# Host-transposed input and seven half-size products for four forget-gate heads in a two-layer decoder kernel

## The diff under test

The host now lays the input down transposed, second tile reversed, in two halves (const_xT), and the kernel multiplies it in place by the norm's weights; the rows of x, needed for the sums of squares and later for the residual, are loaded between the pieces of the first weight matrix. The small late constants are loaded behind the query and gate weights. The forget gate's heads 4 to 7 are computed by seven products of half size, for two heads each, which use the input sums that the queries use; ScalarE copies the first product out, VectorE combines the others and makes four more sums of weight quarters. Two sums for the values' weights move to a later place in VectorE's order. Semaphore counts follow. The core of the diff (tile_sums is unchanged but for its first count):

```diff
+        def f_quarter(j, half):
+            return up_view(1)[:, 4 * j:4 * j + 4, half * T:(half + 1) * T]
+
+        def f_part(a, half):
+
+            return f_all.rearrange("p (h t) -> p h t", t=T)[:, 4 + 2 * half:6 + 2 * half, a * P:(a + 1) * P]
...
-            sp.dma_start(xs[:, 0, :], x[0, 0:P, :]).then_inc(x_in[0], 16)
-            sp.dma_start(xs[:, 1, :], c_turned).then_inc(x_in[1], 16)
...
             f_cols = cols(hg_w_in[0], 2)
-            for i, ks in enumerate((slice(0, 2), slice(2, 4), slice(4, KD))):
+            for i in range(4):
+                ks = slice(2 * i, 2 * i + 2)
+                if i < 2:
+                    half = slice(4 * i, 4 * i + 4)
+                    sp.dma_start(xT[:, half, :], c_xT[:, half, :]).then_inc(x_in[i], 16)
+                else:
+                    if i == 2:
+                        sp.dma_start(xs[:], c_rows.rearrange("(a p) n -> p a n", p=P)).then_inc(x_natural, 16)
                 sp.dma_start(up_view(MIX0)[:, ks, :], f_cols[:, ks, :])\
-                  .then_inc(part_in[i] if i < 2 else loaded[MIX0 % RING], 16)
+                  .then_inc(part_in[i] if i < 3 else loaded[MIX0 % RING], 16)
             load(MIX0 + 1, up_view(1), cols(hg_w_in[0], 3))
             sp.dma_start(rbw, rel_bias).then_inc(rb_in, 16)
             sp.dma_start(bucket, c_bucket).then_inc(rb_in, 16)
             sp.dma_start(future, c_future).then_inc(rb_in, 16)
-            sp.dma_start(masks, c_masks).then_inc(late_in, 16)
-            sp.dma_start(late[:], c_late).then_inc(late_in, 16)
             for c, j in enumerate((0, 1, 6, 7, 4, 5)):
+                if c == 4:
+                    sp.dma_start(masks, c_masks).then_inc(late_in, 16)
+                    sp.dma_start(late[:], c_late).then_inc(late_in, 16)
                 load(MIX0 + 2 + c, up_view(MIX0 + 2 + c), cols(hg_w_in[0], j))
-            sp.wait_ge(nt_done, 4)
-            sp.wait_ge(ms_ready, 2)
-            sp.dma_start(xs[:], c_rows.rearrange("(a p) n -> p a n", p=P)).then_inc(x_natural, 16)
             for j in range(2):
                 load(MIX0 + 8 + j, rows_view(chunk(MIX0 + 8 + j)), row_half(hg_w_out[0], j))
...
                         if x != split:
+                            if layer == 0 and x == 3:
+                                sp.wait_ge(sums_ready, 19)
...
+            act.wait_ge(setup, 1)
+            act.copy(mark[:, 6:7], ones[:, 0:1])
             act.wait_ge(first_in, 16)
-            for a in range(TT):
-                transposed(2 * a + 2, a, 4 + 2 * a, [(xT, 0)])
             act.wait_ge(x_in[1], 16)
+            for j in range(4, KD):
+                i = act.activation(xT[:, j, :], xT[:, j, :], ACT.Copy, scale=wcol[:, 0, j:j + 1])
+                if j % 2:
+                    i.then_inc(hT_act, 1)
+            act.wait_ge(x_natural, 16)
             act.activation(squares[:, 1, :], xs[:, 1, :], ACT.Square, accum_out=ms[:, 1:2]).then_inc(x_squared, 1)
             act.wait_ge(lb_in, 1)
             act.activation(lbw[:, 2:4, :], lbw[:, 0:2, :], ACT.Exp).then_inc(lb_exp, 1)
-            for hp in range(4):
+            def forget_tanh(hp, n):
+                act.wait_ge(f_scaled, n)
                 part = f_all[:, hp * 512:(hp + 1) * 512]
-                if hp < 2:
-                    act.wait_ge(f_scaled, hp + 1)
-                else:
-                    act.wait_ge(f_done, hp + 1)
-                act.activation(part, part if hp < 2 else ps[:, heads_bank(0, hp), :], ACT.Tanh, scale=0.5).then_inc(f_exp, 1)
-                if hp == 2:
-                    act.wait_ge(rb_ready, 1)
-                    act.dma_start(bias_dram, brow).then_inc(bias_moved, 16)
+                act.activation(part, part, ACT.Tanh, scale=0.5).then_inc(f_exp, 1)
+
+            forget_tanh(0, 1)
+            forget_tanh(1, 2)
+            act.wait_ge(f_done, 3)
+            for a in (1, 0):
+                act.copy(f_part(a, 0), ps[:, 4, 0:T].rearrange("p (h t) -> p h t", t=P)).then_inc(copied, 1)
+            act.wait_ge(rb_ready, 1)
+            act.dma_start(bias_dram, brow).then_inc(bias_moved, 16)
+            forget_tanh(3, 7)
+            forget_tanh(2, 9)
...
-            for a in range(TT):
-                transposed(a, a, 4 + 2 * a, [(xT, 0)])
             dve.wait_ge(x_in[0], 16)
+            for j in range(4):
+                i = dve.tensor_scalar(xT[:, j, :], xT[:, j, :], wcol[:, 0, j:j + 1], None, ALU.mult)
+                if j % 2:
+                    i.then_inc(hT_dve, 1)
+            dve.wait_ge(x_natural, 16)
             link(dve.tensor_tensor_reduce(out=squares[:, 0, :], in0=xs[:, 0, :], in1=xs[:, 0, :], scale=1.0,
                                           scalar=0.0, op0=ALU.mult, op1=ALU.add, accum_out=ms[:, 0:1]))
             mean_ready(0, 1, D)
...
             mean_ready(1, 2, D)
             for a in range(TT):
                 dve.wait_ge(rstd_ready, POW_MIX0 + a)
-                dve.tensor_scalar(scale_diag[:, a, :], ident, rstd[:, a:a + 1], None, ALU.mult).then_inc(diag_ready, 1)
+                dve.tensor_scalar(scale_diag[:, a, :], ident[:, ::-1] if a else ident, rstd[:, a:a + 1], None, ALU.mult).then_inc(diag_ready, 1)
             dve.wait_ge(row_done, 1)
             dve.tensor_copy(scale_row, ps[:, 7, 0:T]).then_inc(row_ready, 1)
             dve.wait_ge(row_ready, 1)
             dve.wait_ge(hT_act, 2)
             dve.wait_ge(hT_dve, 2)
             dve.tensor_tensor(hT, xT, scale_row.unsqueeze(1).to_broadcast([P, KD, T]), ALU.mult).then_inc(row_ready, 1)
+            dve.wait_ge(row_ready, 2)
+            tile_sums(hT, h_sums, -1)
+            loaded_in(MIX0 + 1)
+            dve.tensor_tensor(f_quarter(0, 1), f_quarter(0, 1), f_quarter(0, 0), ALU.subtract).then_inc(sums_ready, 1)
             link(dve.tensor_tensor(lbw[:, 4, :], lbl[:, 0, :], lbl[:, 1, :], ALU.max))
             dve.tensor_tensor(lbw[:, 0:2, :], lbl, lbw[:, 4:5, :].to_broadcast([P, 2, H]),
                               ALU.subtract).then_inc(lb_in, 1)
...
+            def forget_combined(dst, src, bank, product_n, ready_n, op=ALU.add):
+
+                dve.wait_ge(f_done, product_n)
+                if ready_n:
+                    dve.wait_ge(f_scaled, ready_n)
+                dve.tensor_tensor(f_part(*dst), f_part(*src), ps[:, bank, 0:T].rearrange("p (h t) -> p h t", t=P), op)\
+                   .then_inc(f_scaled, 1)
+
             forget_scaled(0)
             forget_scaled(1)
-            forget_and_keys(0)
-            forget_and_keys(1)
+            dve.wait_ge(copied, 2)
+            forget_combined((0, 0), (0, 0), 5, 4, 0)
+            dve.wait_ge(f_done, 5)
+            dve.wait_ge(sums_ready, 4)
+            dve.tensor_tensor(f_quarter(0, 1), f_quarter(1, 1), f_quarter(0, 1), ALU.subtract).then_inc(sums_ready, 1)
+            dve.wait_ge(sums_ready, 5)
+            for j in range(2):
+                dve.tensor_tensor(f_quarter(j, 0), f_quarter(0, 1), f_quarter(j, 0), ALU.subtract).then_inc(sums_ready, 1)
+            forget_and_keys(0, 1)
+            forget_combined((1, 0), (1, 0), 5, 7, 0)
+            forget_combined((1, 1), (1, 0), 6, 5, 4)
+            forget_combined((0, 1), (1, 1), 4, 6, 5)
+            forget_combined((1, 1), (1, 1), 0, 8, 5)
+            forget_combined((1, 0), (1, 0), 0, 8, 4)
+            forget_combined((1, 0), (1, 0), 1, 9, 8, ALU.subtract)
             dve.wait_ge(rb_in, 16 * 3)
             dve.wait_ge(rb_done, 1)
             dve.tensor_tensor(brow, ps[0:H, 7, 0:NR], future, ALU.add).then_inc(rb_ready, 1)
             sum_T1(MIX_Q)
-            tile_sums(hT, h_sums, 0)
-            forget_and_keys(2)
-            forget_and_keys(3)
+            forget_and_keys(1, 2)
+            forget_and_keys(3, 3)
+            forget_and_keys(2, 4)
+            dve.wait_ge(q_done, 2)
+            dve.wait_ge(copied, 3)
+            add_product(q_part(0, 0), 3, QSCALE, held).then_inc(q_ready, 1)
             sum_T1(MIX_G)
-            dve.wait_ge(q_done, 2)
-            dve.wait_ge(copied, 1)
-            add_product(q_part(0, 0), 3, QSCALE, held).then_inc(q_ready, 1)
+            dve.wait_ge(q_done, 3)
+            sum_T2(MIX_Q, 8)
+            sum_T34(MIX_Q, 0, 10)
+            dve.wait_ge(q_done, 4)
+            dve.wait_ge(copied, 5)
+            link(add_product(q_part(0, 1), 1, QSCALE, q_part(0, 1)))
+            dve.wait_ge(q_done, 5)
+            link(add_product(held, 2, QSCALE, held))
+            dve.tensor_tensor(q_part(0, 1), q_part(0, 1), held, ALU.add).then_inc(q_ready, 1)
+            sum_T34(MIX_Q, 1, 10)
+            dve.wait_ge(vg_done, 1)
+            sum_T2(MIX_G, 9)
+            dve.wait_ge(q_done, 6)
+            link(add_product(held, 0, QSCALE, held))
+            dve.tensor_tensor(q_part(1, 1), q_part(1, 1), held, ALU.add).then_inc(q_ready, 1)
+            sum_T1(MIX_V)
+            dve.wait_ge(sums_ready, 14)
+            weight_sum(v_T2, mix_quarter(MIX_V, 1, 1), mix_quarter(MIX_V, 0, 1))
             dve.wait_ge(late_in, 2 * 16)
```

(138 more changed lines are left out.)

## The computation

```python
def rms_norm(x, w):
    xf = x.astype(jnp.float32)
    y = xf * lax.rsqrt(jnp.mean(xf * xf, axis=-1, keepdims=True) + EPS)
    return (y * w.astype(jnp.float32)).astype(x.dtype)

def hgrn2_mixer(h, w_in, lower_bound, o_norm, w_out):
    proj = h @ w_in                                   # (256, 1024) @ (1024, 4096)
    q, f_logit, i, g = jnp.split(proj, 4, axis=-1)    # 8 heads of 128 columns each
    f = lb + (1.0 - lb) * jax.nn.sigmoid(f_logit)
    log_f = jnp.log(f)
    k = 1.0 - f
    ...                                               # gated linear recurrence over the tokens
    return (rms_norm(o, o_norm) * silu(g)).reshape(...) @ w_out

hmix = rms_norm(x, mix_norm[0])
x = x + hgrn2_mixer(hmix, ...)
x = x + hier_moe(rms_norm(x, ffn_norm[0]), ...)       # 32 experts, all their weights are streamed
```

## Baseline

| | |
|---|---|
| median of 3 runs | 1151.27 us (1150.76 to 1154.84) |
| profiled execution, its own time | 1153.55 us |
| its span | 1151.6 us |
| TensorE matmul busy | 911.8 us (79%) |
| VectorE busy | 294.0 us (26%) |
| ScalarE busy | 149.2 us (13%) |
| moved by DMA | 446.15 MB, mean 387 GB/s |
| the chain that ended last | DMA 47%, TensorE 47%, VectorE 2% |

### One profiled run, no edit

The page is one execution under the profiler, slowest core; times in us unless marked ns, Lnnn a source line. Parts: engine busy times, 40 slices in busy tenths (PEclk is TensorE's granted clock), DMA queues, the critical chain, the costliest instruction groups (busy, mean ns, idle before and its releaser), DMA issues.

```text
span 1151.6 us, 14429 instructions
## 1 busy us (share of the span) xinstructions
PE 911.8 (79%) x6298; PEld 430.5 (37%) x6298; DVE 294.0 (26%) x515; ACT 149.2 (13%) x342; POOL 24.0 (2%) x27
## 2 busy tenths in 40 slices
PE   9999999784949393939899999969394939393988
PEld 8965664231313141413244565523031413141422
DVE  3689772010101010101038657301010101010101
ACT  2012312010101010101022251201010101010101
POOL 1000110000000000000002101000000000000000
PEclk9999999896979797979899999989697979797999
DMA  9924899999999999999999738899999999999996
GB/s 350 393 87 163 343 397 385 434 426 434 427 431 428 431 430 433 430 429 424 422 416 409 297 127 353 361 431 432 431 429 431 429 431 430 434 429 430 425 423 251
DMA packets 39638, 446.15 MB, mean 387 GB/s; under 512 B 3056, under 2 KB 4384, under 8 KB 22432
## 3 DMA queue, kind: packets, MB, share of 16 engines
q1 hardware_dynamic: 38528, 444.29, 92.0%
q10 hardware_dynamic: 1056, 1.06, 0.3%
HBM read 444.28 MB, written 1.06 MB: 387 GB/s over the span
## 4 chain that ended last, share of the span: by engine, by line
DMA 47%; PE 47%; DVE 2%; SPq 2%; issue 1%; ACT 1%; POOL 0%; POOLq 0%; DVEq 0%
DMA ring<-in_moe_w_in 47%; PE ps L1533 46%; SPq L414 2%; PE ps L1536 1%; DMA xs<-in_x 0%; ACT ps L741 0%; DVE work L1208 0%; DVE ring L910 0%; DVE work L1282 0%; DVE work L1138 0%; DVE work L1361 0%; DVE work L1366 0%; ACT work L737 0%; POOL rstd L564 0%; ACT work L844 0%
## 5 line engine op out<-in xcount | busy, mean ns | idle before, releaser
L1533 PE MATMUL ps<-ring,work 128*32 128x512 f32 (+1 forms) x2448 | 429.5, 644 | 204.3 <-DMA ring<-in_moe_w_in 204.3
L1533 PEld LDWEIGHTS ps<-ring,work 128*32 128x32 f32 (+1 forms) x2448 | 147.5, 131 | 462.1 <-issue 460.9
L1533 PE MATMUL ps<-work 64*32 64x512 f32 (+4 forms) x2194 | 293.9, 557 | 3.0 <-DVE work L1366 1.1
L1358 DVE SCALAR_TENSOR_TENSOR work<-work,ps 128x512 f32<-128x512 f32 x16 | 17.3, 1080 | 629.7 <-ACT work L767 629.7
L1533 PEld LDWEIGHTS ps<-work 64*32 64x32 f32 (+3 forms) x2194 | 112.5, 123 | 173.1 <-issue 168.6
L767 ACT ACTIVATE work<-ps 128x512 f32<-128x512 f32 x16 | 17.5, 1093 | 446.9 <-PE ps L1533 446.9
L1533 PEld LDWEIGHTS ps<-work,xs 128*128 128x128 f32 x512 | 58.8, 192 | 15.1 <-issue 15.1
L1533 PE MATMUL ps<-work,xs 128*128 128x128 f32 x512 | 62.8, 279 | 0.0
L1533 PE MATMUL ps<-work,ring 128*128 128x128 f32 (+1 forms) x352 | 53.7, 313 | 0.3 <-DVE work L902 0.3
L1533 PEld LDWEIGHTS ps<-work,ring 128*128 128x128 f32 x352 | 49.6, 191 | 5.4 <-issue 1.6
L774 ACT COPY work<-ps 128x512 f32<-128x512 f32 x32 | 18.7, 585 | 239.3 <-PE ps L1533 239.3
(11 more groups left out here) (163 smaller groups left out, 380.6 us busy)
## 6 DMA issues: line engine op xcount, KB each, us to landing
ring<-in_moe_w_in SPq DMA_DIRECT2D x38, 4096.0 KB, 30.6
ring<-in_moe_w_in SPq DMA_DIRECT2D x50, 2048.0 KB, 15.2
work<-in_moe_w_out SPq DMA_DIRECT2D x24, 4096.0 KB, 32.0
work<-in_moe_w_out SPq DMA_DIRECT2D x8, 2048.0 KB, 16.7
ring<-in_hg_w_in SPq DMA_DIRECT2D x7, 2048.0 KB, 19.9
work<-in_moe_w_out SPq DMA_DIRECT2D x8, 1024.0 KB, 26.3
work<-in_moe_w_out SPq DMA_DIRECT2D x12, 512.0 KB, 27.6
ring<-in_w_kv SPq DMA_DIRECT2D x3, 2048.0 KB, 29.5
```

Of the source, the lines that this page charges most:

```text
L1358: dve.scalar_tensor_tensor(rows, rows, 1.0, hidden_in(it, u, 6), ALU.add, ALU.mult).then_inc(silu_ready, 1)
L1533: return pe.matmul(o, l, r, start=start, stop=stop)
```

## Forecast, written ahead of the run

TensorE was taken to bound the mixer. An earlier first product (1.75 us) plus 0.2 us net from heads 4 to 7 gave about 2 us, most reaching the end: 1149.5 us, range 1145 to 1155.

## Measured

New time over old: 1.0018, so close to no change.

The changed kernel took 1154.83 us (median of 22 runs, 1151.6 to 1156.92) against 1152.18 us for the kernel before (median of 22 runs). The ratio is 1.0018 with a 95% interval of 1.0011 to 1.0026: slower by about 2.1 us (0.0018 x 1152.18), and the interval leaves out 1; the two medians themselves lie 2.65 us apart. The profiled execution of the changed kernel has a span of 1152.2 us; that is one run, and its place beside the 1151.6 us of before says less than the medians do. The stages inside it can be compared to a tenth of a microsecond.

A forecast was written before the change was run, and what follows sets the result against it.

The forecast's parts named there:

- what TensorE saves in the mixer moves the expert stream forward by about as much: Mixer, 15 to 120 us: TensorE has no idle time, so about 2 us saved should mostly reach the end.
- the first product can start near 6.9 us, 1.75 us earlier, with nothing lost behind it: First forget product: without transposes it waits only for half of xT, its scaling and first weight piece; 1.75 us gained.
- the 1 MB of rows pushes the weight pieces back to about when TensorE wants them: Loads of the first weights: the rows delay later pieces, but only to about when needed; no loss counted.
- the seven half-size products save 1.4 us: Forget heads 4 to 7: 56 products of 128 columns, 12.7 us, replace 32 of 256 columns, 14.15 us.
- a wait for ScalarE's copy gives 1.2 us of that back: Forget heads 4 to 7: fourth product waits for ScalarE's copy behind two tanh passes; about 1.2 us stall, net 0.2 us.
- VectorE's added work does not hold TensorE again: Mixer: about 8 us of added sums and combinations fall where VectorE is about half busy; no TensorE stall.
- its rival: 90 to 120 us: VectorE's 2.3 us values' weight sum makes operands late, some 5 us net, 1156 us; no separate chance.

The follow-up runs named there:

- new input path alone: Kernel before with only transposed input, rows between weight pieces, scaling in place and 8 products of ones; heads 4 to 7 unchanged: 1155.9 us against 1153.28 us, ratio 1.0029.
- old input path: Changed kernel with TensorE transposing the input and rows loaded later, as before; seven half-size products and new order of sums kept: 1151.12 us against 1153.28 us, ratio 0.9985.
- the input path alone and 17: Kernel before with only the changed input path, and 17 in place of 8 products of ones: 1150.46 us against 1151.06 us, ratio 0.9999.

## Looking back

### Why the prediction was wrong

The forecast was about 2 us less, 1149.5 us. The kernel got slower by a factor of 1.0018 (1.0011 to 1.0026), about 2.1 us. That it stayed within 0.5%, which the forecast held likeliest, and within its range to 1155 us, is luck: the loss that it missed happened to be about as small as the gain it counted on. The main cause: with the transposes gone, TensorE stood idle for 3.48 us until the first weights landed, and it then ran the first forget products at half rate until about 13.7 us. That cost 2.72 us, since the same 48 records took 13.15 us, and 10.43 us once the gap had been partly filled with products of ones that feed nothing. With the filling alone the changed kernel came to 0.9999 of the kernel before (0.9986 to 1.0013). That interval overlaps a little with the changed kernel's own; the pair with the new input path alone does not overlap: 1.0029 (1.0014 to 1.0044) with the gap, 0.9999 (0.9988 to 1.0011) with it filled.

Step by step:

- That what TensorE saves in the mixer moves the expert stream forward by about as much: the link held, with the other sign. The delay of 2.23 us at the output gate's first product was 2.50 us where the experts' loads are released, and the medians differ by 2.65 us.
- That the first product can start near 6.9 us, 1.75 us earlier, with nothing lost behind it: this step failed, in two ways. The start came at 8.25 us against 8.65 us, 0.40 us earlier and not 1.75 us: the first half of the transposed input landed at 6.93 us and the first weight piece at about 8.2 us. The step added 0.5 MB at 381 GB/s to the 5.61 us at which the first input tile was there before. For the old loads that would have come out, as their second tile landed at about 6.8 us; the same number of bytes in the new loads came more slowly: from 2 to 5 us the queue moved 171, 197 and 250 GB/s in the changed kernel, and 226, 307 and 365 GB/s before. All four profiles with the new input path moved 147 to 197 GB/s from 3 to 4 us, and all three with the old one 307 to 360 GB/s, so the slower start goes with the new loads. Whether their order or their shape does it was not tried. The larger error is what the sum had no term for, the half rate: the transposes had kept TensorE at work until just before the products. Before, its longest gap there was 0.42 us, and it came to full rate at about 7.1 us, while it transposed.
- That the 1 MB of rows pushes the weight pieces back to about when TensorE wants them: this held for the pieces. With the gap filled the 48 records ran through at 0.22 us each, so no piece was late. But what comes behind them is later too: a small constant then held TensorE for 0.39 us, and with the new input path alone, its gap filled, weights of the output gate that landed at 46.37 us in place of 42.31 us put VectorE's sums back, and TensorE waited 0.83 us.
- That the seven half-size products save 1.4 us: the size was about right: 1.30 us with the old input path.
- That a wait for ScalarE's copy gives 1.2 us of that back: this held for the changed kernel, where a wait of 0.98 us shows and the stretch from the second four heads to the output gate is only 0.05 us shorter than before. But it is no price of the scheme. With the old input path the wait was gone, and the scaled input that feeds the sums was begun 6.6 us earlier (15.91 against 22.49 us). The late rows are only a part of this: in the changed kernel the scales were ready at 16.27 us, and VectorE then idled 5.76 us for the row of scales, whose product the new kernel puts behind the sixth block of (here slow) products.
- That VectorE's added work does not hold TensorE again, and its rival, a loss of 5 us between 90 and 120 us: TensorE had no idle time in that stretch even with VectorE busy 29.24 us of 30. A small part of the rival's mechanism is there: four combinations in a row behind a product at 118.63 us, and about 0.3 us more delay by 190 us.

The account closes: -0.40 us at the start, +2.72 us for the half rate, -0.05 us for the seven products and their wait, is +2.27 us against the measured +2.23 us at the output gate, and about +0.3 us behind it gives the 2.50 us. The half rate alone does not explain why the forecast gain is missing. With the gap filled the output gate starts only 0.54 us earlier than before the change, and the experts' loads are released only 0.29 us earlier. The rest of the forecast 2 us went with the start, 1.35 us short, and with the small waits.

The Trainium skill, in TensorE: Matmul & The Clock Gate, in the part on the HAM clock gate, says that the array is gated to 1.2 GHz when it has been idle and returns to 2.4 GHz once it has been busy. The traces agree: with the new input path alone the granted clock reads 0.50 from 8 to 14 us, the lower of these two levels, behind a gap of 3.73 us, and the records take 634 ns in place of 379 ns. In the changed kernel's own profile the products of ones ahead of the gap already took 421 ns and not 275 ns, so there the clock had not yet risen when the gap began. To ask of each removed piece of TensorE work whether it brought the clock up, or kept it up, would have found the missing term.

### What to carry to other kernels

Work that is removed from TensorE just ahead of a run of products may be what brought its clock up or held it there: look at how long the gap becomes until the next operand lands and, where it grows to some microseconds (here 3.48 us), try to fill it with products that feed nothing. Look also at the durations ahead of the gap, which tell whether full rate had been reached at all. When an input moves behind other loads, follow each thing that is computed from it (here the row of scales, which was put behind the sixth block and kept VectorE waiting for 5.76 us), and price each wait with the change's other half put back, since the two halves of a change can hide or make each other's waits. Bytes divided by a steady rate (here 381 GB/s) said too little about the first 5 us of this kernel.

### What the runs showed of the hardware

- TensorE was at half rate at the start of every profile here: its first records of 128x128, products of ones or transposes, took about 421 ns, where they take about 275 ns at full rate. With the first of them at about 1 us, full rate came at about 3.9 us with the new input path alone, at about 4.1 us in the changed kernel with 17 products of ones, at about 6.5 us with the input path alone and 17, and at about 7.1 us, during the transposes, in the kernel before. In the changed kernel it had not come by 4.8 us.
- A gap of 3.73 us behind full rate was followed by half rate (634 ns a record), and so was a gap of 3.48 us behind half rate (631 ns). Gaps of 0.35, 0.47 and 1.69 us behind full rate were not (379 ns).
- After the long gap the half rate lasted from 8.25 us to about 13.7 us, more than 5 us of back-to-back products. Without any products of ones ahead, the transposes that began at 5.49 us took 3.65 us, and the records of 128x256 were at 379 ns from 10.04 us on. So the way to full rate was not of one length in these runs.
- The granted-clock column can miss such a stretch: it read 1.00 in the changed kernel's profile and 0.50 in that of the input path alone, at the same durations to 3 ns, and it read 1.00 over the slow first products of ones in every profile. The duration of a known form is the surer sign.
- From 3 to 5 us the changed kernel's DMA engines were busy for 0.78 and 0.96 of the time and moved 197 and 250 GB/s. From 4 to 5 us the kernel before moved 365 GB/s at the same 0.96. Later both moved about 385 GB/s, at a share of about 1.05.
